# A two-block transformer step on one core: rows turned inside the former down product, the last down piece in halves, and three edits in the router

## What was changed

It makes five edits: (1) turn_hidden(u) on TensorE moves from the start of unit u+1 into unit u, between k = 1 and k = 2 of down(u-1), for u of 1 and up; (2) in the last unit the first down piece is split in halves, with the turn's read-out between them on ScalarE and VectorE, of the second piece VectorE makes only the half that is used, the selection copy comes first on ScalarE, and VectorE's gather_y comes after all of that; (3) the group penalty is multiplied inside the addition, and ge2 moves ahead of it; (4) cnt is reduced straight from the bank, ahead of the copy; (5) each tile of SEL gets its second step right after its first.

```diff
@@ scalar
             def last_unit(u):
                 i = unit_base(u + 1)
-                split(i)
+                e.activation(sel_last.unsqueeze(1), SELT[:, bass.ds(tile[u], 1), :], ACT.Copy).then_inc(a_selL, 1)
+                e.wait_ge(p_used, i - HL + 1)
+                e.wait_ge(d_raw[i % RAW], 16 * (i // RAW + 1))
+                e.activation(WH[i % HL][:, 0:PC // 2], raw[i % RAW][:, 0:PC // 2], ACT.Copy).then_inc(a_wh, 1)
                 turn_hidden(u)
+                e.activation(WH[i % HL][:, PC // 2:PC], raw[i % RAW][:, PC // 2:PC], ACT.Copy).then_inc(a_wh, 1)
                 split(i + 1)
-                e.activation(sel_last.unsqueeze(1), SELT[:, bass.ds(tile[u], 1), :], ACT.Copy).then_inc(a_selL, 1)
                 e.wait_ge(v_yg, 2 * u)
@@ vector, router
+            e.tensor_tensor(goh, eq, bt(idx[:, :, 0], 4), ALU.subtract).then_inc(own.up(), 1)
+            e.tensor_tensor(ge2, L[:, :, 0:4], bt(gmx, 4), ALU.subtract).then_inc(v_route, 1)
+            after()
             for t in range(T):
-                e.tensor_scalar(goh[:, t, :], eq[:, t, :], idx[:, t, :], -1e30, ALU.subtract,
-                                ALU.mult).then_inc(own.up(), 1)
-            for t in range(T):
-                e.wait_ge(own.sem, own.n - 1)
-                e.tensor_tensor(el[:, t, :].rearrange("p (g c) -> p g c", g=4),
-                                L[:, t, 4:36].rearrange("p (g c) -> p g c", g=4),
-                                bc(goh[:, t, :].unsqueeze(2), P, 4, 8), ALU.add).then_inc(own.up(), 1)
-            e.tensor_tensor(ge2, L[:, :, 0:4], bt(gmx, 4), ALU.subtract).then_inc(v_route, 1)
+                e.scalar_tensor_tensor(out=el[:, t, :].rearrange("p (g c) -> p g c", g=4),
+                                       in0=bc(goh[:, t, :].unsqueeze(2), P, 4, 8), scalar=-1e30,
+                                       in1=L[:, t, 4:36].rearrange("p (g c) -> p g c", g=4), op0=ALU.mult,
+                                       op1=ALU.add).then_inc(own.up(), 1)
...
             e.wait_ge(p_route, P_ROUTE["counts"])
+            e.reduce_sum(cnt, bank[6][:, 0:64].rearrange("p (t b) -> p b t", t=T), AX).then_inc(own.up(), 1)
             e.tensor_copy(CR, bank[6][:, 0:128].rearrange("p (a b) -> p a b", a=4)).then_inc(own.up(), 1)
-            after()
-            e.tensor_tensor(cnt, CR[:, 0, :], CR[:, 1, :], ALU.add).then_inc(own.up(), 1)
-            after()
+            e.wait_ge(own.sem, own.n - 1)
...
                     e.tensor_scalar(SEL[:, t, hs], iota[:, hs], pos[:, t:t + 1], None, ALU.is_equal).then_inc(own.up(), 1)
-                for t in range(T):
-                    e.wait_ge(own.sem, own.n - 1 + t)
+                    after()
                     m = e.scalar_tensor_tensor(out=SEL[:, t, hs], in0=iota[:, hs], scalar=pos2[:, t:t + 1],
@@ vector, last unit
             def last_unit(u):
                 i = unit_base(u + 1)
-                split(i)
+                def half(j, c, n):
+                    s = slice(c * (PC // 2), (c + 1) * (PC // 2))
+                    e.wait_ge(a_wh, split_count(i) + n)
+                    e.tensor_tensor(WL[j % HL][:, s], raw[j % RAW][:, s], WH[j % HL][:, s].bitcast(F32),
+                                    ALU.subtract).then_inc(v_wl, 1)
+                half(i, 0, 0)
                 turn_hidden(u)
+                half(i, 1, 1)
+                half(i + 1, 0, 2)
                 e.wait_ge(p_used, unit_base(u) + 6)
                 gather_y(u - 1)
-                split(i + 1)
@@ tensor
-            def down(u, i, banks=YB):
+            def down(u, i, banks=YB, last=False, between=None):
                 e.wait_ge(v_hil, u + 1)
                 for k in range(3):
-                    if k % 2 == 0:
-                        wh, wl = piece(i + k // 2, 2)
+                    if last:
+                        e.wait_ge(v_wl, split_count(i) + k)
+                    elif k % 2 == 0:
+                        e.wait_ge(v_wl, split_count(i + k // 2))
...
                     if k == 1:
                         m.then_inc(p_used, 1)
+                        if between:
+                            between()
...
             def unit(u):
-                if u:
-                    turn_hidden(u - 1)
+                if u == 1:
+                    turn_hidden(0)
...
                 if u:
-                    down(u - 1, i)
+                    down(u - 1, i, between=lambda: turn_hidden(u))
...
             def last_unit(u):
-                turn_hidden(u)
-                down(u, unit_base(u + 1), GU[(u + 1) % 2])
+                down(u, unit_base(u + 1), GU[(u + 1) % 2], last=True)
```

More of the change, by code:

```diff
@@ L2489, in turn_hidden @@
                 m.then_inc(p_hidT, 1)
-            def down(u, i, banks=YB):
+            def down(u, i, banks=YB, last=False, between=None):
                 e.wait_ge(v_hil, u + 1)
                 for k in range(3):
-                    if k % 2 == 0:
-                        wh, wl = piece(i + k // 2, 2)
+                    if last:
+                        e.wait_ge(v_wl, split_count(i) + k)
+                    elif k % 2 == 0:
+                        e.wait_ge(v_wl, split_count(i + k // 2))
+                    wh, wl = (v[(i + k // 2) % HL][:, :].rearrange("p (k n) -> p k n", k=2) for v in (WH, WL))
                     for hf in range(2):
```

## The program it belongs to

```python
def hier_moe(h, wg, bg, we, be, w_gate, w_up, w_down):
    p_group = jax.nn.softmax(x32 @ wg + bg, axis=-1)
    pg, g_sel = lax.top_k(p_group, 1)                       # 1 of 4 groups
    e_logits = (x32 @ we + be).reshape(t, 4, 8)
    e_in = jnp.take_along_axis(e_logits, g_sel[:, :, None], axis=1)[:, 0]
    top_v, top_i = lax.top_k(e_in, 2)                       # 2 of 8 experts
    gates = jax.nn.softmax(top_v, axis=-1) * pg
    ids = (g_sel * 8 + top_i).reshape(-1)
    order = jnp.argsort(ids); tok = order // 2
    xs = xf[tok]
    sizes = jnp.bincount(ids, length=32)
    hg = lax.ragged_dot(xs, w_gate, sizes)                  # 1024 -> 512
    hu = lax.ragged_dot(xs, w_up, sizes)
    ys = lax.ragged_dot(jax.nn.silu(hg) * hu, w_down, sizes)  # 512 -> 1024
    ys = ys * gates.reshape(-1)[order][:, None]
    return jax.ops.segment_sum(ys, tok, num_segments=t)
```

## Where the time went without the edit

| | us |
|---|---|
| median of 3 runs | 1052.33 |
| lowest, highest | 1051.25, 1052.91 |
| the profiled execution | 1052.15 |
| its span | 1050.4 |

### Profiler output for the unedited kernel

One profiled execution on the slowest core, in us unless ns is written; L12 is line 12 of the kernel. 1 busy time (PEld: TensorE's weight loads), 2 busy tenths in 40 slices (PEclk: granted clock), 3 DMA queues, 4 the chain that ended last, 5 costly groups with the idle time before them and its releaser, 6 DMA issues. The chain is left out here.

```text
span 1050.4 us, 14956 instructions
## 1 busy us (share of the span) xinstructions
PE 1024.9 (98%) x5574; PEld 867.9 (83%) x5574; DVE 844.0 (80%) x1091; ACT 665.8 (63%) x833; POOL 33.2 (3%) x40
## 2 busy tenths in 40 slices
PE   7999999999999999999999999999999999999997
PEld 6778999999999788989878778787878787777775
DVE  5856776766777767887868799999999999999976
ACT  5554655555565746566544677777777777777754
POOL 1001000000000100100220000000000000000000
PEclk9999999999999999999999999999999999999998
DMA  9734447464624445333204889998989898999971
GB/s 343 266 121 140 148 174 231 144 227 156 206 85 161 160 163 164 121 123 120 81 33 182 316 322 379 358 385 347 389 349 387 348 385 349 370 364 373 364 281 43
DMA packets 82712, 253.61 MB, mean 241 GB/s; under 512 B 4161, under 2 KB 42177, under 8 KB 62657
## 3 DMA queue, kind: packets, MB, share of 16 engines
q1 hardware_dynamic: 82624, 252.50, 63.9%
HBM read 251.44 MB, written 1.05 MB: 240 GB/s over the span
## 5 line engine op out<-in xcount | busy, mean ns | idle before, releaser
L1061 DVE TENSOR_TENSOR WL<-raw,WH 128x2048 fp32r<-128x2048 f32 x232 | 497.8, 2176 | 95.6 <-ACT WH L544 95.5
L544 ACT ACTIVATE WH<-raw 128x2048 fp32r<-128x2048 f32 x232 | 421.5, 1823 | 91.3 <-PE bank L1991 75.7
L1989 PE MATMUL bank<-WH,MXH 128*128 128x512 f32 x552 | 218.8, 396 | 0.2 <-DVE WL L1061 0.2
L1991 PE MATMUL bank<-WH,MXL 128*128 128x512 f32 x552 | 215.4, 390 | 0.0
L1990 PE MATMUL bank<-WL,MXH 128*128 128x512 f32 x552 | 214.9, 389 | 0.0
L1989 PE MATMUL bank<-HTH,WH 128*128 128x256 f32 x576 | 165.3, 287 | 2.4 <-DVE HTL L1084 1.2
L1990 PE MATMUL bank<-HTL,WH 128*128 128x256 f32 x576 | 162.9, 283 | 0.0
L1991 PE MATMUL bank<-HTH,WL 128*128 128x256 f32 x576 | 162.9, 283 | 0.0
L1989 PE MATMUL bank<-WH,HTH 128*128 128x512 f32 x348 | 138.6, 398 | 3.3 <-DVE WL L1108 1.5
L1990 PE MATMUL bank<-WL,HTH 128*128 128x512 f32 x348 | 136.1, 391 | 0.0
L1991 PEld LDWEIGHTS bank<-WH,MXL 128*128 128x128 f32 x552 | 103.6, 188 | 22.4
(11 more groups left out here) (393 smaller groups left out, 1097.8 us busy)
## 6 DMA issues: line engine op xcount, KB each, us to landing
raw<-in_exp_w_up SPq DMA_DIRECT2D x52, 1024.0 KB, 7.4
raw<-in_exp_w_gate SPq DMA_DIRECT2D x52, 1024.0 KB, 8.1
raw<-in_exp_w_down SPq DMA_DIRECT2D x52, 1024.0 KB, 6.8
raw<-in_w_in SPq DMA_DIRECT2D x34, 1024.0 KB, 5.1
raw<-in_w_up SPq DMA_DIRECT2D x22, 1024.0 KB, 5.4
raw<-in_w_down SPq DMA_DIRECT2D x11, 1024.0 KB, 5.2
raw<-in_w_out SPq DMA_DIRECT2D x8, 1024.0 KB, 4.9
raw<-in_w_o SPq DMA_DIRECT2D x4, 1024.0 KB, 6.6
```

The costliest lines, as they stand in the source:

```text
L544: e.activation(WH[i % HL][:, 0:n], raw[i % RAW][:, 0:n], ACT.Copy).then_inc(a_wh, 1)
L1061: e.tensor_tensor(l, r, h.bitcast(F32), ALU.subtract).then_inc(v_wl, 1)
L1989: e.matmul(out_, ah, bh, start=start, stop=False)
L1991: return e.matmul(out_, al, bh, start=False, stop=stop)
```

## Timing with the edit

The edit hardly moved the run time (-0.16%).

The changed kernel takes **1050.22 us** in the median of 14 runs (1049.58 to 1051.59). The kernel before, 14 runs beside it, takes 1051.84 (1051.25 to 1054.06). The ratio is 0.9984, interval 0.9977 to 0.9991: 1.6 us, or 0.16%, faster. The sign was forecast, the size was not: 2.9 us stood in the sum, and 1.6 lies under the 0.2% that the prediction called "faster". The time is inside the range of 1048.0 to 1051.0, in part by luck: the median of the kernel before was 0.5 us lower in these 14 runs than the 1052.33 that the forecast started from, so the time misses 1049.4 by 0.8 us and the gain misses 2.9 by 1.3.

The account below looks back on a forecast made before the run. TensorE's own work was taken to bound the units, waits and a slow clock the last unit, small VectorE steps the router. Tail 2.4 plus router 0.53, steady units 0, made 2.9 us: 1049.4 against 1052.33, range 1048.0 to 1051.0.

Parts of the forecast that it names:

- Router, 0.53: Router: penalty 0.06, counts 0.17 and selection 0.30 us gained, carried through to the units.
- Steady units: 0 us: Units before the last: moving the turn leaves TensorE's work the same, so nothing is gained or lost.
- the third rival: Steady units: the turn inside down uncovers a weight load, costing 5.8 us over 24 units, 1055.2 us; chance 0.06.
- Tail, 2.4: Last unit and after: down product and plain pair end 2.85 us earlier, less 0.45 given back.
- VectorE's entry was not left at 1022.47: Last unit: forecast kept VectorE's piece starting at 1022.47, with turned rows ready at 1024.15.
- with the pipeline's ends about 0.45 us is given back: First back product: TensorE waits some 0.3 us for VectorE's low parts, about 0.45 with the pipeline's ends.
- The slow clock cost 1.61 us: Last down product: 18 products took 5.98 us where full clock would save 1.61; counted as gained.
- VectorE was only waiting for ScalarE: Last unit: rival with no VectorE entry of its own, rows ready at 1022.9, time 1048.8 us; chance 0.12.
- The clock still falls: Last unit: rival where TensorE's idling still brings the slow stretch, gain 1.8 us with the router, 1050.5; chance 0.12.
- TensorE's entry to the last unit did not grow to 4 us: Last unit: rival where TensorE's entry grows to 4 us and the clock falls as before, 1052.9 us; chance 0.08.

Follow-up runs that it names:

- the turn by the pair: Changed kernel with the turn behind k = 2, right ahead of the plain pair, instead of behind k = 1: 1050.96 us, 0.9987 of the kernel before.
- the first set: Experiments with the router edits, the moved turn, the half pieces or idle products, each put into the kernel before, which took 1052.18 us in 35 runs.
- the turn alone: Kernel before with only the turn moved into down, whole pieces in the last unit, router as before: 1052.80 us against 1052.18, 1.0001.
- the halves alone: Kernel before with only edit 2, the last pieces in halves; turn at the head of the last unit, router as before: 1052.94 us against 1052.18, 1.0009.
- the filler: Kernel before plus 12 idle TensorE products between the last turn and the last down product: 1053.83 us against 1052.18, 1.0014.
- the router alone: Kernel before with only edits 3 to 5 (penalty, counts, selection by tile): 1051.52 us against 1052.18, 0.9992.
- gather_y first: Changed kernel, turn behind k = 2, ScalarE copying only half of the second down piece, VectorE's gather_y ahead of its last half: 1049.81 us, 0.998 of the kernel before.
- the experts alone: Changed kernel with the router of before, so edits 1 and 2 together: 1051.42 us against 1051.98, 0.9991.

## Looking back

### Why the prediction was right or wrong

**Router, 0.53: right.** 0.09, 0.22 and 0.30 against 0.06, 0.17 and 0.30, and 0.49 to 0.54 us in two profiles. The reduce from PSUM costs less than the copy's time that was put in for it: the copy starts 0.13 us after it, and the first step on cnt 0.20 after that.

**"Steady units: 0 us": wrong by 0.6.** The swap was worked out as equal work, and it is. No weight load came bare, so the third rival is out. But each interruption of the stream of split products leaves the next products 0.232 instead of 0.227 us apart, and there are two in a unit now. Every undisturbed unit with the turn inside k takes 17.22, with the turn by the pair 17.20, and without the move 17.19 or 17.20, in twelve profiles. Why a turn leaves that behind is open.

**Tail, 2.4: 2.0 in the profiles, less in the medians.** The steps came out as worked: the down product at 4.39 us (4.37), the last low part at 1035.67 (1035.5 on the scale of before, 0.15 to be added). VectorE's entry was not left at 1022.47: it came at 1021.96, and the down product started 0.5 us sooner than forecast. Two steps failed. One is "with the pipeline's ends about 0.45 us is given back", which was 1.36: on the scale of before the plain pair came 3.39 us sooner, not 2.85, and the first addition 2.03, not 2.4. The half microsecond by which TensorE started earlier was worth nothing, since the low parts ended where the forecast had them. The rest, 0.37, is a step that the forecast left out: VectorE's own way from its last low part to the additions, 1.13 us, which before lay hidden in 2.37 us (1036.31 to 1038.68). TensorE's last two products after that low part cover 0.80 of it; 0.33 stands bare on the chain, where before it was 0.02. In the six profiles whose low parts still hold TensorE at the end, this bare step is 0.33 to 0.40 us. With it the limit is VectorE's, and an earlier down product alone is worth nothing more.

The other is the base. "The slow clock cost 1.61 us" was counted as if every execution of before had paid it. Of the 89 executions of before in the three sets, 28 have a mean granted clock of 0.997 or less, as the profiled one had. The mean stands in for the fall: of the twelve profiles the three at 0.997 have windows of 0.50 in the last unit, the nine above it have none. The median of the 28 is 1052.77, that of the others 1051.95. Of 25 executions of the changed kernel one has it. So the fall nearly ends with the change, but it was there in a third of the executions, and was worth 0.8 us in these medians: some 0.3 us in all, not 1.6. That the shorter wait ended it is not shown. In the first set the turn alone, the halves alone and the filler have it in 3 of 33 executions, though TensorE stood for 1.3 to 2.2 us in each one's profile; the kernel before has it in 13 of 35 there, and the router alone in 4 of 12. VectorE would have been the limit without the fall too, by an estimate from the two profiles: 1036.31 + 1.13 = 1037.44 for the first addition, 1.24 before the 1038.68 of the slow clock. That would leave 2.03 - 1.24 = 0.8 us for the tail, and 1.0 with the 0.2 behind it. The medians give more: among executions without the fall it is 1051.95 - 1050.36 = 1.6 us, and since router -0.5 and units +0.6 cancel, about 1.6 would be the tail's. No profile of the kernel before without the fall was taken, so this stays open; the interval of the ratio, 0.7 us each way, takes in both.

**The rivals.** "VectorE was only waiting for ScalarE" is half right. VectorE has an entry of its own: with the halves alone it began 1.00 us after ScalarE's half had ended (1022.23 against 1021.23), with gather_y first 1.16 (1022.12 against 1020.96), the latter named as issue. In ten of the twelve profiles it began 0.3 to 1.6 us after ScalarE's piece. But in the changed kernel's profile ScalarE entered 0.66 us later than before, its half ended at 1021.92, and VectorE began at 1021.96: there the name of the wait may be the truth. Of two entries the later one counts. ScalarE's whole second piece did hold VectorE's third half, by 0.46 us, as that rival had it; the forecast had this half waiting for nobody. "The clock still falls" happened in 1 of 25, by the mean clock. TensorE's entry to the last unit did not grow to 4 us: its loads idled 0.74 us in the changed kernel's profile.

**What stays open.** The entries scatter from one kernel and execution to the next. From gate_hidden to the first piece VectorE took 3.1 to 4.8 us in twelve profiles, and ScalarE stood 4.1 to 4.7 ahead of its first copy. In a steady unit of the kernel before (from 822 to 841) ScalarE's longest idle stretch is 1.63 us, so the long one belongs to the last unit; that it is the entry to other code is argued from its place, not shown. Since the entries set the start of the down product, a tail read from one profile is good to about 1 us, and the split of 1.6 us into tail and units is not sharper than that.

### What to carry to other kernels

An engine that turned to other code of this data-dependent program stood for 3 to 5 us, whatever wait the profile named: look for it wherever work moves to the far side of a branch, and at the exit as well as the entry. Before a stretch of slow clock is counted as a gain, count in how many executions it is there; one profile can't say. And two edits may be worth something only together: by the profiles the early turn needs the half piece ahead of it, and the half piece needs the early turn. The times lean the same way (1.0001 and 1.0009 alone, 0.9991 together), but their intervals touch.

### What was unexpected of the hardware

- **The length of the idle stretch doesn't decide the clock's fall.** A wait of 1.34 us was followed by windows of 0.50 in the kernel before and with the router alone, and by 1.00 with the halves alone; 1.53 us in the filler left it at 1.00, as did 1.43 us with the experts alone, and 2.17 us with the turn alone did not. One and the same kernel has it in 28 of 89 executions. The Trainium skill ("TensorE: Matmul & The Clock Gate", Part 1) says that the chip watches activity in a free-running window and that runs of one kernel differ by it. The scatter agrees, but no run here shows the window.
- **Entering other code**: 3.1 to 4.8 us on VectorE, 4.1 to 4.7 on ScalarE; TensorE 1.02 at its entry, and 1.53 more behind its first few products in the filler. Leaving the nest cost VectorE 1.1 to 1.8 us. The Trainium skill ("Runtime: NRT & Kernel Launch", Instruction fetch mechanics) names a fetch behind a taken branch as a stall. The waits with no releaser agree with that (4.68 us on ScalarE in the changed kernel, 3.79 on VectorE with gather_y first); no run here shows the fetch itself.
- **Products after an interruption** of four turns or a plain pair start 0.232 us apart instead of 0.227, for at least five products (831.19 to 832.35 in the changed kernel).
